# Last stages of a hybrid decoder layer on eight cores: twelve places for raw weights instead of eight, another order of FFN 2's steps, and norms computed bank by bank

## The edit

Four things are changed. Four more raw places lie where t_hi, t_lo, t_tok and u_tok were; those move to other buffers, and the first four units beyond the old ones are loaded as soon as the last weights of the compression are used, ahead of the block with the attention. FFN 2 begins with gate and up of steps 0 and 1, and from there on gate and up run two steps ahead of down. The last two units of the out-projection and of down go through bank 4 first and then through bank 5, so that the squares and the product with the gain of bank 4 can begin before bank 5 is done. And u_tok, FFN 2's input, is no longer made from h_tok: h_tok times the pre-gain and the product of both gains are made during the scores, and the norm's result is added to them; the residual h_tok itself is made later.

```diff
--- before.py
+++ after.py
@@ -116,7 +116,7 @@
 U_GATE = U_FFN2 + 6 * ITERS
 U_END = U_GATE + KC
 
-RAWS, MORE = 3, 8
+RAWS, MORE = 3, 12
 RAW_MORE = U_OUT + 6
 assert RAW_MORE % RAWS == 0
 UNIT_OF = {n: U_IN + i for i, n in enumerate(IN_UNITS)}
@@ -138,7 +138,7 @@
     return FFN1_ROUNDS + u - U_IN + 1
 
 
-FFN2_STEPS = [("gu", 0)] + [x for t in range(ITERS) for x in ([("gu", t + 1)] if t < LAST else []) + [("down", t)]]
+FFN2_STEPS = [("gu", 0), ("gu", 1)] + [x for t in range(ITERS) for x in ([("gu", t + 2)] if t + 2 < ITERS else []) + [("down", t)]]
 FFN2_AT = {}
 for _step in FFN2_STEPS:
     FFN2_AT[_step] = U_FFN2 + sum(4 if s[0] == "gu" else 2 for s in FFN2_STEPS[:FFN2_STEPS.index(_step)])
@@ -324,6 +324,7 @@
     over_h = Region(h_at, late_at)
     ksT = over_h.take("ksT", [P, SEQ])
     kwT = over_h.take("kwT", [P, WINW])
+    gk_at = over_h.at
     gk = over_h.take("gk", [P, PAIRS, SEQ])
     hid_rows = over_h.take("hid_rows", [CMPW, 2, P])
     hid = over_h.take("hid", [P, 2, CMPW])
@@ -362,10 +363,12 @@
     more_at = over_u.at
     probT = over_u.take("probT", [P, 4, HALF])
     kend = over_u.take("kend", [P, NT, PAIRS * P])
-    assert over_u.at == more_at + 4 * MORE // 2 * UNIT
-
-    w_more = [place("w_more0", [P, MORE // 2, UNIT], F32, x_at), place("w_more1", [P, MORE // 2, UNIT], F32, more_at)]
+    assert over_u.at == more_at + 4 * 4 * UNIT
+
+    w_more = [place(f"w_more{i}", [P, 4, UNIT], F32, at0) for i, at0 in enumerate([f_at, x_at, more_at])]
+    assert MORE == 4 * len(w_more)
     early_gains = over_u.take("early_gains", [P, len(EARLY_GAINS), D])
+    over_q = Region(over_u.at, u_end)
     qz = over_u.take("qz", [P, HEADS, 2, P])
     kdec = over_u.take("kdec", [P, PAIRS, P])
     ge = over_u.take("ge", [P, PAIRS, P])
@@ -376,11 +379,11 @@
     sig = over_prob.take("sig", [P, D])
 
 
-    over_kv = Region(f_at, f_at + 4 * 4 * SEQ)
-    t_hi = over_kv.take("t_hi", [P, KC, P], F32R)
-    t_lo = over_kv.take("t_lo", [P, KC, P], F32R)
-    t_tok = over_kv.take("t_tok", [P, D])
-    u_tok = over_kv.take("u_tok", [P, D])
+    t_hi = over_q.take("t_hi", [P, KC, P], F32R)
+    t_lo = over_q.take("t_lo", [P, KC, P], F32R)
+    over_gk = Region(gk_at, gk_at + 4 * PAIRS * SEQ)
+    t_tok = over_gk.take("t_tok", [P, D])
+    u_tok = over_gk.take("u_tok", [P, D])
     over_g = Region(g_at, x_at + 4 * KC * SEQ)
     sg2 = over_g.take("sg2", [P, 2, 2 * P])
     h2 = over_g.take("h2", [P, 2, 2 * P])
@@ -423,7 +426,7 @@
     w1_used, hid_silu, hid_turned, hid_kept = sem("w1_used"), sem("hid_silu"), sem("hid_turned"), sem("hid_kept")
     cmp_ready, cmp_kept, gate_done = sem("cmp_ready"), sem("cmp_kept"), sem("gate_done")
     mask_rounded = sem("mask_rounded")
-    gains_loaded, late_loaded, p_loaded = sem("gains_loaded"), sem("late_loaded"), sem("p_loaded")
+    gains_loaded, gains_joined, late_loaded, p_loaded = sem("gains_loaded"), sem("gains_joined"), sem("late_loaded"), sem("p_loaded")
     p_hi_ready, p_lo_ready = sem("p_hi_ready"), sem("p_lo_ready")
     q_zeroed, own_exp, qz_ready = sem("q_zeroed"), sem("own_exp"), sem("qz_ready")
     kend_turned, kend_kept = sem("kend_turned"), [sem("kend_kept_act"), sem("kend_kept_dve")]
@@ -434,7 +437,7 @@
     r_ready, p_scaled, o_summed = sem("r_ready"), sem("p_scaled"), sem("o_summed")
     head_squared, head_rms, head_rstd, o_scaled = sem("head_squared"), sem("head_rms"), sem("head_rstd"), sem("o_scaled")
     turned, t_hi_ready, t_lo_ready = sem("turned"), sem("t_hi_ready"), sem("t_lo_ready")
-    unit_used, e_kept = sem("unit_used"), sem("e_kept")
+    unit_used, first_bank_done, e_kept = sem("unit_used"), sem("first_bank_done"), sem("e_kept")
     tok_squared, tok_joined, tok_rms, tok_rstd, tok_scaled, tok_h, u_tok_ready = (
         sem("tok_squared"), sem("tok_joined"), sem("tok_rms"), sem("tok_rstd"), sem("tok_scaled"), sem("tok_h"), sem("u_tok_ready"))
     silu2_done, h2_done, h2_turned, h2_hi_ready, h2_lo_ready = (
@@ -453,7 +456,7 @@
 
     def raw(u):
         i = raw_slot(u)
-        return w_raw[:, i, :] if i < RAWS else w_more[(i - RAWS) // (MORE // 2)][:, (i - RAWS) % (MORE // 2), :]
+        return w_raw[:, i, :] if i < RAWS else w_more[(i - RAWS) // 4][:, (i - RAWS) % 4, :]
 
     def loads_to(u):
 
@@ -1216,6 +1219,10 @@
             for i in range(NW1 + 2, 2 * NW1):
                 load_w1(sp, i)
             for u in range(U_OUT, U_OUT + 4):
+                sp_load(sp, u)
+
+            sp.wait_ge(w1_used, 2 * NW1)
+            for u in range(RAW_MORE + RAWS, RAW_MORE + RAWS + 4):
                 sp_load(sp, u)
 
         @block.gpsimd
@@ -1761,7 +1768,7 @@
 
 
     FFN2_EVENTS = {FFN2_AT["gu", t] + (3 if t > 0 else 0) + SLOTS: ("silu", t) for t in range(ITERS)}
-    FFN2_EVENTS.update({FFN2_AT["gu", t + 1] + (1 if t > 0 else -1) + SLOTS: ("split", t) for t in range(LAST)})
+    FFN2_EVENTS.update({FFN2_AT["gu", t + 1] + (1 if t > 2 else 2) + SLOTS: ("split", t) for t in range(LAST)})
     FFN2_EVENTS[FFN2_AT["down", LAST - 1] + SLOTS] = ("split", LAST)
 
     with nc.Block() as block:
@@ -1777,11 +1784,11 @@
                 sp_load(sp, u)
 
             sp.wait_ge(go_done, 1)
-            for u in range(RAW_MORE + RAWS, RAW_MORE + RAWS + MORE // 2):
+            for u in range(RAW_MORE + RAWS + 4, RAW_MORE + RAWS + 8):
                 sp_load(sp, u)
 
             sp.wait_ge(pv_done, len(KEY_TILES))
-            for u in range(RAW_MORE + RAWS + MORE // 2, RAW_MORE + RAWS + MORE):
+            for u in range(RAW_MORE + RAWS + 8, RAW_MORE + RAWS + MORE):
                 sp_load(sp, u)
             sp.dma_start(late_gains[:, :, :], A["late_gains"]).then_inc(late_loaded, 16)
             for u in range(RAW_MORE + RAWS + MORE, U_END):
@@ -1816,10 +1823,10 @@
                 to = PLE_NORM + at if at else r
                 act.activation(squares_out[:, c:c + n], src, ACT.Square, accum_out=tok_stat[:, 0, to:to + 1]).then_inc(tok_squared, 1)
 
-            def bank_squares(r, done, scaled):
-
-                tok_square(r, PS[:, 4, :], 0, HALF, 0, done)
-                tok_square(r, PS[:, 5, :], HALF, HALF, 1, (tok_scaled, scaled))
+            def bank_squares(r, nth, done):
+
+                tok_square(r, PS[:, 4, :], 0, HALF, 0, (first_bank_done, nth))
+                tok_square(r, PS[:, 5, :], HALF, HALF, 1, done)
 
             def tok_sqrt(r, ready, doubled=False):
 
@@ -1885,7 +1892,7 @@
 
 
             round_to(U_OUT + SLOTS + 2, U_OUT + KC + SLOTS - 2)
-            bank_squares(MIX_NORM, used(U_OUT + KC), 1)
+            bank_squares(MIX_NORM, 1, used(U_OUT + KC))
             tok_sqrt(MIX_NORM, (tok_joined, 1))
             hi_set(2)
             hi_set(3)
@@ -1921,7 +1928,7 @@
                 act_round(act, u, used(u - SLOTS + 1))
 
             act.activation(tok_stat[:, 1, PLE_NORM + 1:PLE_NORM + 2], eps[:, 0:1], ACT.Sqrt)
-            bank_squares(FFN2_NORM, used(U_GATE), 3)
+            bank_squares(FFN2_NORM, 2, used(U_GATE))
             tok_sqrt(FFN2_NORM, (tok_joined, 2), doubled=True)
             hi_set(4)
             hi_set(5)
@@ -1963,22 +1970,18 @@
                 dve.tensor_tensor(tok_stat[:, 0, r:r + 1], tok_stat[:, 0, r:r + 1], tok_stat[:, 0, PLE_NORM + at:PLE_NORM + at + 1], ALU.add)\
                    .then_inc(tok_joined, 1)
 
-            def gained(gain, squared):
-
-
-                dve.tensor_tensor(t_tok[:, HALF:D], PS[:, 5, :], gain[:, HALF:D], ALU.mult).then_inc(tok_scaled, 1)
+            def gained(to, gain, b, squared):
+
+                cols = slice(b * HALF, (b + 1) * HALF)
                 dve.wait_ge(tok_squared, squared)
-                dve.tensor_tensor(t_tok[:, 0:HALF], PS[:, 4, :], gain[:, 0:HALF], ALU.mult).then_inc(tok_scaled, 1)
-
-            def residual(r, nth, after_half=None):
-
-                scale = tok_reciprocal(r)
+                dve.tensor_tensor(to[:, cols], PS[:, 4 + b, :], gain[:, cols], ALU.mult).then_inc(tok_scaled, 1)
+
+            def residual(scale, nth):
+
                 dve.wait_ge(tok_scaled, nth)
                 for b in range(2):
                     cols = slice(b * HALF, (b + 1) * HALF)
                     dve.scalar_tensor_tensor(h_tok[:, cols], t_tok[:, cols], scale, h_tok[:, cols], ALU.mult, ALU.add).then_inc(tok_h, 1)
-                    if after_half is not None:
-                        after_half(b)
 
             def sum_branches(x):
 
@@ -2051,6 +2054,14 @@
                     dve.wait_ge(a_ready, 1)
                     dve.tensor_tensor(at_sb[:, :].rearrange("p (h n) -> p h n", h=HEADS), PS[:, 4, :].rearrange("p (h n) -> p h n", h=HEADS),
                                       gla_causal[:, :].unsqueeze(1).to_broadcast([P, HEADS, P]), ALU.mult).then_inc(a_masked, 1)
+                if it == 2:
+                    dve.wait_ge(gains_loaded, 16)
+                    dve.wait_ge(qz_ready, 5)
+                    dve.wait_ge(v_act, owner_rank(V_AT["h", 0]))
+                    dve.wait_ge(v_dve, owner_rank(V_AT["h", 1]))
```

(61 more changed lines are left out.)

## What the kernel has to compute

```python
h = h + 0.5 * rmsnorm(swiglu(rmsnorm(h, ffn1_pre_g)), ffn1_post_g)         # FFN 1
proj = rmsnorm(h, mix_pre_g) @ w_in                                        # NSA and GLA inputs
...                                                                        # attention, per head
mix = concat([o_nsa, o_gla]) @ w_out                                       # 8 units of weights
h = h + rmsnorm(mix, mix_post_g)                                           # MIX_NORM
u = rmsnorm(h, ffn2_pre_g)                                                 # PRE_NORM
f = (silu(u @ w_gate) * (u @ w_up)) @ w_down                               # FFN 2, 66 units
h = h + 0.5 * rmsnorm(f, ffn2_post_g)                                      # FFN2_NORM
h = h + rmsnorm((p @ ple_proj) * sigmoid(h @ ple_gate), ple_post_g)        # 2 and 8 units, PLE_NORM
```

## The kernel as it stood

| | |
|---|---|
| time, median of 3 runs | 1079.91 us (1075.22, 1079.91, 1221.24) |
| time of the profiled execution | 1077.09 us |
| its span, slowest core (core 2) | 1075.3 us |
| spans of the cores | 1066.6 to 1075.3 us |
| PE busy | 1038.5 us (97%) |
| DVE busy | 731.7 us (68%) |
| ACT busy | 427.9 us (40%) |
| read from HBM | 106.76 MB a core, 100 GB/s over the span |

### Profiler output for the unedited kernel

How to read it: one execution, slowest core, us unless ns; L and a number is a source line. 1 busy time by engine, 2 the same in 40 slices (tenths; PEclk the granted TensorE clock), 3 DMA queues, 4 the chain that set the end, 5 groups by cost and what they waited for, 6 DMA issues and landing times. The chain is left out here.

```text
span 1075.3 us, 12997 instructions; the slowest of 8 cores (1066.6 to 1075.3 us)
## 1 busy us (share of the span) xinstructions
PE 1038.5 (97%) x4908; PEld 851.5 (79%) x4908; DVE 731.7 (68%) x1106; ACT 427.9 (40%) x684; POOL 3.6 (0%) x18
## 2 busy tenths in 40 slices
PE   7999999999999999999999999989999999989985
PEld 6878888888888888888888888867897866868765
DVE  5896856667575867667585757887613535789875
ACT  6663223232323223232323134542313446487774
POOL 0000000000000000000000000000000000000000
PEclk9999999999999999999999999998999999999997
DMA  8112111121111111121211115101542142799990
GB/s 256 40 40 79 59 40 59 40 79 40 55 44 59 59 42 57 50 69 40 73 34 51 59 59 183 72 0 66 178 155 98 40 123 79 237 298 328 330 331 21
DMA packets 32573, 108.12 MB, mean 101 GB/s; under 512 B 3688, under 2 KB 4480, under 8 KB 32256
## 3 DMA queue, kind: packets, MB, share of 16 engines
q1 hardware_dynamic: 32368, 107.25, 31.1%
q10 hardware_dynamic: 144, 0.05, 0.0%
HBM read 106.76 MB, written 0.52 MB: 100 GB/s over the span
## 5 line engine op out<-in xcount | busy, mean ns | idle before, releaser
L841 PE MATMUL PS<-x_op,r_hi 128*128 128x512 f32 x1120 | 344.8, 389 | 0.0
L841 PEld LDWEIGHTS PS<-x_op,r_hi 128*128 128x128 f32 x1120 | 210.2, 188 | 43.7
L841 PE MATMUL PS<-x_op,r_lo 128*128 128x512 f32 x560 | 217.8, 389 | 0.0
L863 PE MATMUL PS<-h_hi,r_hi 128*128 128x512 f32 x352 | 138.0, 392 | 0.8 <-ACT fT L951 0.5
L863 PE MATMUL PS<-h_lo,r_hi 128*128 128x512 f32 x352 | 137.7, 391 | 0.0
L863 PE MATMUL PS<-h_hi,r_lo 128*128 128x512 f32 x352 | 137.7, 391 | 0.0
L969 DVE TENSOR_TENSOR fT<-fT,PS 128x512 f32<-128x512 f32 x160 | 105.8, 682 | 36.6 <-PE PS L863 36.6
L841 PEld LDWEIGHTS PS<-x_op,r_lo 128*128 128x128 f32 x560 | 105.1, 188 | 21.8
L540 ACT ACTIVATE r_hi<-w_raw 128x512 fp32r<-128x512 f32 x108 | 66.7, 622 | 101.6 <-PE PS L863 87.5
L540 ACT ACTIVATE r_hi<-s_raw 128x512 fp32r<-128x512 f32 x80 | 49.2, 626 | 91.3 <-PE PS L863 33.6
L863 PEld LDWEIGHTS PS<-h_hi,r_hi 128*128 128x128 f32 x352 | 66.4, 189 | 15.8 <-ACT fT L951 0.9
(11 more groups left out here) (334 smaller groups left out, 1663.3 us busy)
## 6 DMA issues: line engine op xcount, KB each, us to landing
w_raw<-in_weights SPq DMA_DIRECT2D x116, 512.0 KB, 3.8
w_more<-in_weights SPq DMA_DIRECT2D x56, 512.0 KB, 12.5
xT<-in_xt SPq DMA_DIRECT2D x2, 2048.0 KB, 14.3
w<-in_cmp_w SPq DMA_DIRECT2D x16, 256.0 KB, 4.0
x_first<-in_xt SPq DMA_DIRECT2D x7, 512.0 KB, 11.4
early_gains<-in_early_gains SPq DMA_DIRECT2D x1, 1536.0 KB, 8.9
late_gains<-in_late_gains SPq DMA_DIRECT2D x1, 1024.0 KB, 12.5
w_raw<-in_weights SPq DMA_DIRECT2D x4, 128.0 KB, 5.7
```

The costliest lines, as they stand in the source:

```text
L841: mm = pe_.matmul(PS[:, bank, :], a, b, start=(OPENS[i] and j == 0 and s == 0), stop=(j == PAIRED - 1 and s == 2), skip_group_check=True)
L863: mm = pe_.matmul(PS[:, ring[r % 4], :], a, b, start=(c == 0 and s == 0), stop=(c == 1 and s == 2))
```

## Measured

Change in run time: -0.46%.

The changed kernel took 1073.19 us (median of 10 runs, 1070.1 to 1075.4) beside 1079.35 us of the kernel before. The ratio is 0.9954 with a 95% interval of 0.9935 to 0.9972, so 5.0 us less (3.0 to 7.0). The ratio and the spans in the table further down leave out runs in which the cores of a die ran at a lower clock and took longer, such as those of the kernel before that took up to 1221.24 us; the plain medians keep them, which is why they lie 6.2 us apart and not 5.0. The profiled execution took 1072.49 us; its cores span 1062.8 to 1070.8 us.

What follows compares the result with a forecast made beforehand. The prediction took weight transfers, at 1.57 us a unit, to bound FFN 2. Savings of 6.3 + 0.7 + 0.45 + 0.4, about 8 us, off some 1078 us gave 1070 us, range 1064 to 1076.

Steps and rivals of the forecast that it cites:

- Four places: In FFN 2, four weight units taken off the transfer stream at 1.57 us each: 6.3 us, nearly all coming back.
- The length of the stall: In FFN 2 from 1010 to 1050 us, TensorE has 33.05 us of work in 40 and stands still for 7 us.
- Gate and up two steps ahead of down: In FFN 2, removes the wait for h_lo but saves little while DMA still paces: 0.7 us.
- The norm ahead of FFN 2: Parts save some 1.7 us on u_tok, but lo_set stands behind two more products of 0.70 us: 0.4 us left.
- The norm behind FFN 2: After FFN 2's last matmul, bank by bank takes the first product out of the chain: about 0.45 us less.
- The clock in the gate stage stays low: After 1050 us the clock of 0.66 stays, since the gap ahead of the gate matmuls is still over 4 us.
- The feared way to a loss: During the scores, VectorE's added products wait for gains behind four early loads; rounding before FFN 2 starts later: 1083 us.

## Afterwards

### Why the prediction was right, and what it left out

The time was forecast at 1070 us, 8 us less than before, and came out at 1073.19 us, 5.0 us less (ratio 0.9954, 0.9935 to 0.9972). The main cause is the one that was named: FFN 2 was paced by the weight stream, and four units loaded ahead of the attention took that many out of it. With everything changed but those four places the stage of FFN 2 took 103.05 us and the kernel 1078.0; with the places too, 96.85 and 1073.19 us. The forecast was too large by 3 us because two costs at the barrier ahead of the attention were not in its sum: the issue time of the early loads, 1.0 us, and a clock lost on five of eight cores after it, 1.65 us. Its gains were right in sum (7.85 us forecast, 7.7 measured in the stages), partly by luck: the places alone gave less than forecast and the norm ahead of FFN 2 more. FFN 2 is here the stage from the last matmul of the small product ahead of it to the last of the down product; stage times are medians of the eight cores.

- **Four places: forecast 6.3 us (four units at 1.57 us).** Right in kind, the size depends on what else is changed. With the four places alone the stage of FFN 2 went from 104.25 to 99.1 us, 5.15 us less; with everything but the places it was 103.05 us, and with the places too 96.85, 6.2 us less. Between 970 and 1010 us the transfers ran at 314 to 350 GB/s over 20 us in all kernels and on all cores. The Trainium skill, "DMA: Bandwidth & Descriptors", section Specifications, gives about 358 GB/s as a core's share of HBM bandwidth; the 334 GB/s of the kernel before, with the DMA engines busy all the time, lie a little below that.
- **The length of the stall: read as 7 us, was 5.9.** The stretch that was read ended at 1050 us and FFN 2 at 1048.9, so 1.1 us of the norm's gap was counted as stall. This was also the core with the longest stall, 5.9 us in the last 38.9 us of the stage. The sum took the four units' time, 6.3 us, on the ground that the stall was as long as that. In the middle of the cores it was a little shorter. With the four places alone TensorE idled only 0.1 us in the last 45 us of the stage, against 3.8 before, so the 5.15 us that they gave are the whole stall. Of these 3.6 us were idle time of the stage (7.3 us before, 3.7 with the places) and the rest busy time (97.0 and 95.4 us), as matmuls right behind a wait start further apart, and for a few us at a lower clock on three of eight cores.
- **Gate and up two steps ahead of down: forecast 0.7 us.** Right, 0.95 us (97.8 us with the old order, 96.85 with the new one; 0.8 us if the two cores at a slow clock are left out). The trace before named h_lo, the low part that down needs, as TensorE's largest wait in FFN 2, 5.1 us on core 2, and that was the mark of late units in VectorE's queue: with the new order and without the four places it fell to 0.7 us while the stage lost only 1.2 us, and with the places and the old order it fell to 1.0 us.
- **The norm ahead of FFN 2: forecast 0.4 us.** Too small. The norms bank by bank and the input made from parts took the stage from 99.1 to 97.8 us, 1.3 us. TensorE's idle time in the first 10 us of the stage fell from 2.2 to 1.23 us. The two products that stand ahead of t_lo (the low part of FFN 2's input) cost 0.60 us each in a row, not the 0.70 of one that stands alone, and the second u_tok no longer waits for a half of h_tok. The added 1.4 us on VectorE, which the prediction feared for the rounding, cost nothing that can be seen: over the next 20 us the idle time was 1.37 us with the places alone and 1.25 with the norms and parts as well, and it is the order of steps that took it on to 0.67.
- **The norm behind FFN 2: forecast 0.45 us.** Right within 0.15 us: the gap from the last matmul to the gate matmuls is 5.3 us instead of 5.6.
- **The clock in the gate stage stays low.** Right: the stage takes 13.2 us beside 13.15, and on core 2 the clock is 0.66 in the 10 us around the gap in both kernels.
- **Left out: the barrier, 1.0 us.** SyncE issues the four loads at the very end of a block, 1.94 us for the four, and all engines wait for it at the barrier. TensorE's idle time there went from 1.03 to 2.07 us.
- **Left out: the clock behind the barrier, 1.65 us.** After the longer idle time five of eight cores ran at the lower clock for a while: three needed 3.60 instead of 1.94 us for the first 16 transposes, at a granted clock of 0.53, two 2.41 and 2.84 us, and the scores took 54.0 us on all five instead of 52.4. With the four loads issued behind the barrier both costs were gone on all eight cores (1.03 us, and 52.4 us of scores instead of 54.0), and the median span of the cores fell by another 1.3 us. For the slowest core, 1072.23 us beside 1073.19, that gain could not be told from scatter.
- **The feared way to a loss**, VectorE's added products waiting during the scores for gains behind the early loads, did not occur. On core 2 of the changed kernel the gains landed 13.8 us after their issue at 874.7 us, and the product that needs them began at 893.6 us without idle time ahead of it. The three cores that kept their clock took the 52.4 us of the kernel before for the scores.

The six terms add up: 5.15 us by the places, 1.3 by the norms and parts, 0.95 by the order and 0.3 in the gap behind FFN 2, less 1.04 at the barrier and 1.65 in the scores. That is 5.0 us, beside 5.0 measured. What each part of the change gives depends on what stands beside it: without the four places order and norms together gave 1.2 us in FFN 2, and with them 2.25.

On one core the weight stream still came last. On core 3 of the changed kernel's profile FFN 2 took 101.1 us. Its waits (first line) and its chain (second line) show what the kernel before showed, a late landing, at 1034.2 us, with VectorE's queue behind it:

```profile
PE PS L2232 <- DVE h_lo L2125: 2.0, 1, 2.0
...
1013.35 20.88 DMA w_more<-in_weights
```

Behind that wait its clock was 0.66 from 1037.0 to 1041.5 us. On this core twelve places were not enough. What stays open is why that core's transfers came later than those of the others, and how long an idle time TensorE can bear at the barrier without losing its clock.

### What to carry to other kernels

When a stage is paced by the transfers, units moved to a quiet stretch come back at their full transfer time, up to the length of the stall (here four units of 1.57 us gave 5.15 to 6.2 us); a wait that the trace lays to a small product on VectorE may be a landing further up the same queue, and a change of order then only moves it. A load that nobody waits for still costs where its issue stands: ahead of a barrier its issue time is everybody's time, while the same four issues one line behind it run beside the work. When reading a stall from a table by stretches, end the stretch where the stage ends.

### What the runs showed of the hardware

- A DMA issue of 512 KB takes SyncE about 0.5 us (1.94 us for four ahead of the barrier, 2.10 behind it).
- The idle time alone does not decide whether the clock is lost after the barrier. With 1.0 us of idle time ahead of the transposes none of 24 cores (three kernels) lost its clock. With 1.8 to 2.8 us 18 of 24 did (the three kernels that issue the early loads ahead of it); core 7 of the changed kernel idled 2.14 us at the barrier and kept the full clock, core 2 idled 1.95 us and lost it. The Trainium skill, "TensorE: Matmul & The Clock Gate", section "What's actually happening", says that the activity monitor's window runs free of the kernel; the 2.14 us that kept the clock beside the 1.95 us that lost it agree with that.
- Two neighbouring cores can fall together to a clock of 0.81 for all of FFN 2, 109.2 us for the stage instead of 97.6 on the other cores, while the other two of the same die stay at 1.00. This was profiled once. By the mean clock of whole runs, 0.966 to 0.969 on just two cores, it fits 3 of 27 runs of the kernel before and 4 of 10 with the old order, always on the pairs 0 and 1, 2 and 3, 4 and 5 or 6 and 7. The Trainium skill, the same page, section "Seeing it yourself", tells of a peak-current limit that takes the whole die to 13/16 of the clock, which is 0.81; the level agrees, the extent does not: here a pair had it, and the measurement decides.
